# A hybrid attention, recurrence and expert block: tile 3's output passes in another order, and part of the expert weights loaded behind the first two

## What was changed

Tile 3 starts with pass C of both column halves, then A and B of the first, then A and B of the second. Pass C of tile 3 waits for the high half of the attention's output. A new semaphore, `low_used`, is raised behind the second of the two C passes; SyncE then issues the down weights of place 2 and all three loads of place 3. Gate and up of place 2 and the spare set still wait for `mix_done` of the last pass.

```diff
--- before.py
+++ after.py
@@ -325,6 +325,7 @@
         rows_loaded = sem("rows_loaded")
         mix_done = sem("mix_done")
         mix_raw = sem("mix_raw")
+        low_used = sem("low_used")
         mix_sq = sem("mix_sq")
         mix_var = sem("mix_var")
         mix_root = sem("mix_root")
@@ -640,9 +641,11 @@
             load_gate_up(sp, 1, ring_w(1), expert_loaded[1])
             sp.wait_ge(pv_done, len(PAIRS))
             load_down(sp, 1, ring_w(1), slot_loaded[1])
+            sp.wait_ge(low_used, 1)
+            load_down(sp, 2, ring_w(2), slot_loaded[2])
+            load_ring(sp, 3, 3)
             sp.wait_ge(mix_done, LAST_MIX)
-            load_ring(sp, 2, 2)
-            load_ring(sp, 3, 3)
+            load_gate_up(sp, 2, ring_w(2), expert_loaded[2])
             load_expert(sp, SPARE, spare_w[0], spare_loaded)
             sp.wait_ge(x2_ready, NT)
             sp.dma_start(gate_row, mod_vector(GATE2).partition_broadcast(P)).then_inc(rows_loaded, 16)
@@ -1077,12 +1080,14 @@
                 last.then_inc(table_mm, 1)
 
             MIX_USES = ((0, 0, "AB"), (0, 1, "AB"), (1, 0, "ABC"), (0, 0, "C"), (0, 1, "C"), (1, 1, "ABC"), (2, 0, "ABC"), (2, 1, "ABC"),
-                        (3, 0, "ABC"), (3, 1, "ABC"))
+                        (3, 0, "CAB"), (3, 1, "CAB"))
 
             def mix_pass(use, part):
 
                 t, n, parts = MIX_USES[use]
                 first, last_part = parts[0] == part, parts[-1] == part
+                if part == "C" and use >= 8:
+                    pe.wait_ge(attn_hi, NT)
                 if part == "A":
                     pe.wait_ge(attn_out, t + 1)
                     if use == 0:
@@ -1106,6 +1111,8 @@
                     last = pe.matmul(ps[bank][:], left, right, start=(first and m == 0), stop=(last_part and m == KD - 1))
                 if last_part:
                     last.then_inc(mix_done, 1)
+                if use == 9 and part == "C":
+                    last.then_inc(low_used, 1)
 
             XG_STEPS = (((1, 0), (1, 1)), ((1, 2), (2, 0)), ((2, 1), (2, 2)), ((3, 0), (3, 1)), ((3, 2),))
             MIX_STEPS = {7: ((0, "A"),), 8: ((0, "B"),), 9: ((1, "A"),), 10: ((1, "B"),), 11: ((2, "A"), (2, "B")), 12: ((2, "C"),),
@@ -1134,15 +1141,15 @@
             pe.wait_ge(nmax_ready, 2 * len(PAIRS))
             pe.wait_ge(probT_even, len(PAIRS))
             pe.wait_ge(probT_odd, len(PAIRS))
+            mix_pass(8, "C")
+            mix_pass(9, "C")
             mix_pass(8, "A")
             mix_pass(8, "B")
-            mix_pass(8, "C")
             tokens_T(0)
             mix_pass(9, "A")
-            mix_pass(9, "B")
             router(0)
             tokens_T(1)
-            mix_pass(9, "C")
+            mix_pass(9, "B")
             positions(0)
             router(1)
             tokens_T(2)
```

## The program it belongs to

```python
mix = jnp.concatenate([y_attn, y_rnn], axis=-1) @ w_out[l]
x = x + gate1 * rms_norm(mix, g_post_mix[l])

h2 = rms_norm(x, g_pre_ffn[l]) * (1 + scale2) + shift2
y = hierarchical_moe(h2, w_router_group[l], b_router_group[l], w_router_expert[l],
                     b_router_expert[l], w_gate[l], w_up[l], w_down[l])
x = x + gate2 * rms_norm(y, g_post_ffn[l])
# inside hierarchical_moe: top-1 group, top-2 experts in it, then for each expert
#   act = silu(h @ w_gate) * (h @ w_up) * weight;  out += act @ w_down
```

## Where the time went without the edit

| | |
|---|---|
| time, median of 3 runs | 677.89 us (671.43, 677.89, 679.13) |
| the profiled execution's own time | 667.25 us |
| its span | 665.4 us |
| mean granted clock of TensorE | 0.93 |
| TensorE busy (matmul) | 552.2 us, 83% |
| VectorE / ScalarE / GpSimd busy | 340.2 / 175.4 / 183.0 us |
| moved by DMA | 167.48 MB, mean 252 GB/s |

### Profiler output for the unedited kernel

One profiled execution on the slowest core, in us unless ns is written; L12 is line 12 of the kernel. 1 busy time (PEld: TensorE's weight loads), 2 busy tenths in 40 slices (PEclk: granted clock), 3 DMA queues, 4 the chain that ended last, 5 costly groups with the idle time before them and its releaser, 6 DMA issues.

```text
span 665.4 us, 9184 instructions
## 1 busy us (share of the span) xinstructions
PE 552.2 (83%) x3235; PEld 368.8 (55%) x3235; DVE 340.2 (51%) x822; ACT 175.4 (26%) x333; POOL 183.0 (28%) x220
## 2 busy tenths in 40 slices
PE   1749999999999967999996699997989999988800
PEld 1328864466665644666886366654556666655400
DVE  3276446458999568865467333331323433333327
ACT  4151134321206567544474100000000000000123
POOL 1081633033416001940010463322223323321100
PEclk9868999999999988999995799998989999999965
DMA  9991200339683605303249779999999999999453
GB/s 362 390 344 44 96 32 0 126 128 322 239 322 130 254 1 195 155 1 100 86 161 414 297 221 365 379 388 378 391 404 400 401 407 383 397 396 403 172 225 162
DMA packets 41044, 167.48 MB, mean 252 GB/s; under 512 B 12132, under 2 KB 12164, under 8 KB 25904
## 3 DMA queue, kind: packets, MB, share of 16 engines
q1 hardware_dynamic: 34880, 156.42, 62.3%
q0 software_dynamic: 5984, 10.57, 4.6%
q10 hardware_dynamic: 144, 0.00, 0.0%
HBM read 162.69 MB, written 12.67 MB: 264 GB/s over the span
## 4 chain that ended last, share of the span: by engine, by line
PE 66%; DMA 16%; DVE 8%; issue 3%; POOL 2%; ACT 2%; SPq 2%; POOLq 0%; DVEq 0%
PE ps L1187 14%; PE ps L1206 7%; PE ps L1106 7%; PE ps L949 6%; DMA region_qk<-in_w_up_dram 5%; PE ps L912 5%; DMA region_w<-in_w_up_dram 5%; PE ps L906 4%; PE ps L902 4%; DMA region_w<-in_w_in_dram 4%; PE ps L1171 4%; PE ps L885 3%; PE ps L837 2%; POOL split_w L454 2%; PE ps L1195 2%
## 5 line engine op out<-in xcount | busy, mean ns | idle before, releaser
L1187 PE MATMUL ps<-region_w,region_y 128*64 128x256 f32 x736 | 87.4, 391 | 7.6 <-DMA region_w<-in_w_up_dram 5.9
L1187 PEld LDWEIGHTS ps<-region_w,region_y 128*64 128x64 f32 x736 | 62.4, 141 | 38.7 <-issue 14.3
L457 POOL TENSOR_TENSOR split_w<-region_w,split_w 128x512 fp32r<-128x512 f32 x40 | 52.2, 1336 | 112.3 <-ACT split_w L444 112.3
L1544 ACT ACTIVATE region_y<-ps 64x256 f32<-64x256 f32 x32 | 12.1, 377 | 248.4 <-PE ps L1187 248.4
L2041 DVE TENSOR_TENSOR region_y<-region_y,ps 64x256 f32<-64x256 f32 x32 | 13.5, 423 | 121.8 <-ACT region_y L1544 121.8
L774 POOL DMA_INDIRECT y_dram<-region_y,small x32 | 32.2, 1006 | 149.0 <-DVE region_y L2062 148.1
L1206 PE MATMUL ps<-region_w 128*64 128x512 f32 x176 | 42.6, 601 | 9.5 <-issue 8.6
L912 PE MATMUL ps<-split_w 128*128 128x512 f32 x128 | 36.8, 416 | 6.1 <-POOL split_w L454 6.1
L902 PE MATMUL ps<-split_w 128*128 128x512 f32 x128 | 35.3, 420 | 4.7 <-ACT split_w L1290 4.7
L762 POOL DMA_INDIRECT region_t<-h_dram,small x32 | 31.4, 981 | 28.1 <-POOL small L759 28.1
L1171 PEld LDWEIGHTS ps<-ident,region_t 64*128 64x128 f32 x256 | 30.6, 200 | 12.7 <-issue 12.7
(11 more groups left out here) (271 smaller groups left out, 957.5 us busy)
## 6 DMA issues: line engine op xcount, KB each, us to landing
region_w<-in_w_gate_dram SPq DMA_DIRECT2D x23, 1024.0 KB, 20.7
region_w<-in_w_up_dram SPq DMA_DIRECT2D x23, 1024.0 KB, 24.8
region_w<-in_w_down_dram SPq DMA_DIRECT2D x22, 1024.0 KB, 26.8
region_w<-in_w_ada_dram SPq DMA_DIRECT2D x16, 1024.0 KB, 6.0
region_w<-in_w_ada_dram SPq DMA_DIRECT2D x4, 2048.0 KB, 17.4
region_w<-in_w_in_dram SPq DMA_DIRECT2D x4, 2048.0 KB, 13.0
region_v<-in_w_down_dram SPq DMA_DIRECT2D x8, 1024.0 KB, 24.4
region_qk<-in_w_gate_dram SPq DMA_DIRECT2D x7, 1024.0 KB, 18.8
```

Source lines behind the costliest of these rows:

```text
L457: eng.tensor_tensor(lo[:, row, :], raw(w)[:, row, :], hi[:, row, :], ALU.subtract).then_inc(pchain, 1)
L1187: last = pe.matmul(ps[2 + j % 2][CAP * m:CAP * m + CAP, 0:FE], xgT[:, j % 2, k, :], (w_g, w_u)[m][:, k * FE:(k + 1) * FE], start=(k == 0), ...
```

## Measured

Run time went up by 1.4%.

The changed kernel took 679.27 us (median of 4 runs: 676.11, 678.59, 679.95, 680.59), the kernel before 674.66 us (668.64 to 679.13): a ratio of 1.0143, 95% interval 1.0095 to 1.0192. (Every ratio here leaves the slowest, disturbed runs of each kernel out, and the medians don't, so the two medians lie only 0.7% apart.) The profiled execution spans 676.8 us against 665.4.

A forecast was written before the change was run, and what follows sets the result against it. The prediction took the routing on VectorE, which holds the first gather and the weights behind it, as the bound. Earlier loads gain nothing and scaling adds +0.3 us, about zero in sum: 677 us, range 670 to 681.

The forecast's parts named there:

- The low half of w_out is free about 5.6 us behind attention: Tile 3's output projection: low half freed near 334.7 us, not 345.67; 4.2 MB of expert weights start some 11 us sooner.
- +0.3 us for the scaling of the transposed tokens: Tile 0's transposes before the router: ScalarE and VectorE scaling has one pass to hide behind, not two; costs +0.3 us.
- The earlier loads gain nothing: Expert weight loads: ending near 362 instead of 370 us only lengthens the gap before the first gather; gain zero.
- TensorE is at its filler products until past the landing of the gather: Behind the routing: TensorE runs filler matmuls until 378.20 us, past the gather's landing, so earlier loads gain nothing there.
- The strongest way to a slower end: Routing chain before the gather: later scaling and earlier traffic push it 3 us or more, giving 681 us; over 1% slower: 0.08.
- 677 us, within 1%: Whole kernel: about no change, since earlier runs spread from 671 to 679 us, more than any effect found; chance 0.82.

## Afterwards

### Why the prediction missed the measured difference although the kernel behaves nearly as it said

**The main cause of the measured +1.4% lies in which executions were compared, not in the changed program.** Timed again in 12 runs beside 35 of the kernel before, the changed kernel took 671.97 against 673.64 us, a ratio of 0.9995 (0.9953 to 1.0036). The kernel before timed against itself ran from 667.81 to 680.06 us. And of the 11.4 us between the first two traces 9.5 were there before any instruction that the change moves.

The traces say where executions part. All numbers are in us, apart from the clock, which is TensorE's granted clock as a share of full speed. The first two rows are of the first comparison (four runs each). "Loads put back" is the changed kernel with only its pass order kept, "loads later" the kernel before with the loads held back by about 5.5 us, "fillers" has seven matmuls that nothing reads in TensorE's waits before 51 us. The 61 products are those behind the first products of the sparse attention's index; the recurrence group is the first full group of 24 products of the recurrence branch's projection; "behind attention" is when attention's last product has ended; the last slot product ends the routing.

| traced execution | span | clock 62 to 66 us | first index products start | next 61 products take | recurrence group starts | behind attention | from there to the last slot product | from there to the end |
|---|---|---|---|---|---|---|---|---|
| before | 665.4 | 1.00 | 54.43 | 9.75 | 187.39 | 329.10 | 40.89 | 295.41 |
| after, first comparison | 676.8 | 0.61 | 57.10 | 13.59 | 193.10 | 338.63 | 41.00 | 297.17 |
| before, again | 667.7 | 1.00 | 54.28 | 11.44 | 188.13 | 329.67 | 40.91 | 297.12 |
| after, again | 669.3 | 1.00 | 55.97 | 9.99 | 188.48 | 333.16 | 40.99 | 295.15 |
| after, loads put back | 678.4 | 0.50 | 58.01 | 13.78 | 194.21 | 339.83 | 40.97 | 297.60 |
| before, loads later | 672.0 | 1.00 | 55.40 | 9.77 | 187.95 | 332.61 | 40.92 | 298.47 |
| before, fillers | 678.0 | 0.69 | 56.18 | 13.71 | 192.31 | 337.92 | 40.92 | 299.16 |
| after, fillers | 667.9 | 1.00 | 55.52 | 9.78 | 187.71 | 329.30 | 40.99 | 297.61 |

The last column is the span less what stands ahead. The stretch with the changed order takes 40.97 to 41.00 us, with the old order 40.89 to 40.92: the change costs about 0.1 us of TensorE's path. In the first six rows the start of the recurrence group moves by 6.8 us and the end of attention by 10.7 us, for programs that are the same up to there. The part behind the routing varies by 4.0 us over all eight, and not with the change: the kernel before has both 295.41 and, with fillers that stand 300 us earlier, 299.16. Over the 83 executions of the four comparisons made after the first (the kernel before and the changed one again, loads put back, loads later) the time goes with the mean granted clock at a correlation of -0.82, worked out from each run's listed clock and time.

Two places carry what stands ahead of attention's end. The first is near 60 us, where the clock was 0.50 to 0.69 in three traces and 1.00 in five (0.50 is the level of 1.2 GHz, 1.00 that of 2.4). The 61 products took 13.6 to 13.8 us in the three and 9.8 to 10.0 in four of the others (11.4 in one), so the low clock costs about 4 us there. It is not all of the early delay of the changed kernel's first trace: 2.7 of its us stood already at the first index products, 2.1 of them because the input weights had landed at 37.7 us and not at 35.7, and 0.8 came back before the recurrence group, for which the kernel before waited on a load until 186.3 us. That gives 2.7 + 3.8 - 0.8 = 5.7. The second place is the work between the recurrence group and attention's end. Where the clock from 240 to 250 us was 0.92 and 1.00, this way took 141.7 and 141.5 us; at 0.83 and 0.84 it took 144.7 both times, at 0.70 and 0.66 145.6 and 145.5; the two with fillers had 1.00 with 141.6 and 0.66 with 145.6. Sixteen products near 250 us took 3.85 us in the trace of 1.00 and 5.46 in that of 0.83.

The skill page "TensorE: Matmul & The Clock Gate" of the Trainium skill (Part 1, What's actually happening) says of this clock that "the default state is throttled, and activity releases the throttle". The trace agrees for the routing stretch, where TensorE is busy 3.29 of 7 us and has 0.50; it doesn't settle the early fall, since the two traces with fillers both had 1.00 from 50 to 53 us and an idle TensorE for 2.54 us just before 53.1 and 53.3, and only one of them fell to 0.50 behind it.

What stays open: why four of four first runs of the changed kernel were long. If runs fall as the 35 of the kernel before did, of which 11 reached 676.11 us, four in a row come in about one case in a hundred (0.314 to the fourth); with the share of the changed kernel's own later runs, 2 of 12, in fewer than one in a thousand. By the plain medians, 679.27 against 674.66, the difference is 0.7%, and drawing four and four at random from those 35 gives as much, in this direction, in about one draw of eight (an estimate). So the draw is a sufficient cause for the medians and a rare one for the four runs, and something particular to that session is not excluded. Nor is it settled what makes an execution lose its clock at 50 to 66 us; it is nothing that only the changed program has, since the kernel before with fillers lost it too. A steady cost of 1.4% in the changed program is excluded: of its 12 later runs two reach 676.11 us, and their ratio is at most 1.0036.

**Point by point.**

- *The low half of w_out is free about 5.6 us behind attention, and the expert loads that go over it start 11 us sooner.* Right: 5.70 and 10.9 us.
- *Five passes of tile 3 stand ahead of the router in either order; +0.3 us for the scaling of the transposed tokens, which has less to hide behind.* The count was right. The cost was not there: the router starts 12.02 us behind attention in both, so one pass was enough to hide the scaling. Over the whole routing the change costs 0.1 us, and that arises later, where VectorE first takes up the slot positions, 27 us behind attention.
- *The earlier loads gain nothing, since the next weights wait for the gather (the load of the first expert's tokens) and the gather for the routing.* Right. From 37 to 44 us behind attention the DMA queues moved 3 GB/s where they had moved 381, SyncE's wait for the gather stayed at 24.8 us (24.7), and the next set was issued 47.29 us behind attention (47.21).
- *TensorE is at its filler products until past the landing of the gather.* Right where the loads are at their place or earlier. With the loads 5.5 us later, the gather took 7.54 us beside a full DMA, TensorE waited for it, and the first expert's gate and up ended 59.34 us behind attention instead of 56.4 to 57.15.
- *The strongest way to a slower end: routing pushed by 3 us or more.* It didn't happen: 0.1 us. The number of that rival, 681 us, was near the measured 679.27 for another reason.
- *677 us, within 1%, because runs spread from 671 to 679 us, more than any effect found.* This is the step that failed. The forecast took three runs for the width of the measurement and let that width stand against a real effect only, as if it could not make a difference between the two kernels by itself: 0.82 for within 1%, 0.08 for slower by more. The comparison of four and four came out at +1.43%, while the changed stretch cost 0.1 us. The runs of the kernel before went from 664.49 to 680.10 us once there were 35, and traces of programs that are the same up to there end attention up to 10.7 us apart. That 679.27 us lay inside the forecast 670 to 681 was luck: no term of the forecast leads there. Its likeliest case, no change, is what the later comparison of 12 and 35 runs found.

### What to carry to other kernels

When two traces of nearly the same program differ, line them up at an event just ahead of the edit before reading a single wait: here 9.5 of 11.4 us were already there. An earlier load is worth something only if the load that follows it is not held by something else; look for the wait at the end of the burst, not at its start. And where single executions spread by 2%, a difference of 1.4% between four and four runs asks for the kernel timed against itself.

### What the runs showed of the hardware

- The granted clock of TensorE from 62 to 66 us came out at 0.50, 0.61, 0.69 or 1.00 in executions whose instructions up to there were the same or differed by seven fillers. Below 1.00 the 61 products from about 57 us on took 13.6 to 13.8 us, else 9.8 to 11.4.
- Two programs with the same fillers had a clock of 1.00 up to 53 us and the same wait of 2.54 us before 53.1 and 53.3 us. One then fell to 0.50 (56 to 60 us) and the other stayed at 1.00, and 4.6 us lay between them from there on.
- An indirect gather of 64 rows, 256 KB, took 7.54 us beside weight loads, which ran at 422 GB/s in the first 3.2 us of it; in the kernel before, the gather was issued at 372.79 us and the load released by it at 376.31, 3.5 us later, with a DMA share of 0.44 over 372 to 379 us.
